# Projections of a two-layer encoder: the 64-row sample tile's high and low parts stacked as one 128-column stationary operand, and six weight slots in the two input products

## The diff under test

The high-part buffer `xt_hi` gets 64 more columns, which hold the low part of the sample tile. For the sample tile the matmuls high by high and low by high become one, with 128 stationary columns: its result has the high part's product in rows 0 to 63 of the bank and the low part's in rows 64 to 127. In the last step of the contraction it comes after the high by low matmul. Whoever reads the bank adds the two halves first: in the input products a copy and an addition (`join_halves`), in the output products a second addition. Both input products get six slots for weight pieces instead of five; the output products keep five. The rotary scratch of layer 0 goes from two buffers to one. The x1 tiles that feed the MLP keep their low part in `xt_lo`. The scratch for dynamic DMA is set to 1024 bytes.

```diff
 COLS = 512
 QUARTER = KT // 4
 W_SLOTS = 5
+IN_SLOTS = 6
...
         split = Room(nc, "", max(keep_b.at, keep_c.at))
-        xt_hi = split.take("xt_hi", [P, KT, TOK], F32R)
+        xt_hi = split.take("xt_hi", [P, KT, TOK + DEC], F32R)
         xt_lo = split.take("xt_lo", [P, KT, TOK], F32R)
+        xt = xt_hi, xt_lo
...
     def next_pieces(self, j):
 
-        return range(4 * j + W_SLOTS, min(4 * j + 4 + W_SLOTS, self.n))
...
+        return range(4 * j + self.slots, min(4 * j + 4 + self.slots, self.n))
...
             for k in range(QUARTER):
                 kk = QUARTER * q + k
                 first, last = kk == 0, kk == KT - 1
-                pe.matmul(out[0:b - a, 0:w], xt_hi[:, kk, a:b], self.hi[:, s, k, 0:w], start=first, stop=False)
-                pe.matmul(out[0:b - a, 0:w], xt_hi[:, kk, a:b], self.lo[:, s, k, 0:w], start=False, stop=False)
-                mm = pe.matmul(out[0:b - a, 0:w], xt_lo[:, kk, a:b], self.hi[:, s, k, 0:w], start=False, stop=last)
+                if t == SAMPLE:
+                    stacked = lambda: pe.matmul(out[:, 0:w], xt_hi[:, kk, SEQ:TOK + DEC], self.hi[:, s, k, 0:w], start=first, stop=last)
+                    if not last:
+                        stacked()
+                    mm = pe.matmul(out[0:b - a, 0:w], xt_hi[:, kk, a:b], self.lo[:, s, k, 0:w], start=False, stop=False)
+                    if last:
+                        mm = stacked()
+                else:
+                    pe.matmul(out[0:b - a, 0:w], xt_hi[:, kk, a:b], self.hi[:, s, k, 0:w], start=first, stop=False)
+                    pe.matmul(out[0:b - a, 0:w], xt_hi[:, kk, a:b], self.lo[:, s, k, 0:w], start=False, stop=False)
+                    mm = pe.matmul(out[0:b - a, 0:w], xt_lo[:, kk, a:b], self.hi[:, s, k, 0:w], start=False, stop=last)
             if t == NT - 1 and q < 3:
                 mm.then_inc(self.used, 1)
         mm.then_inc(self.done, 1)
...
+def join_halves(dve, link, bank, total, joined, n):
+
+
+    w = total.shape[1]
+    link(dve.tensor_copy(total, bank[DEC:2 * DEC, 0:w]))
+    dve.tensor_tensor(total, bank[0:DEC, 0:w], total, ALU.add).then_inc(joined, 1)
+    dve.wait_ge(joined, n)
+
...
+        tmp = room.take("rope_tmp", [P, 2, 8, HD], F32)
+        total = xr[:, 1, 0:COLS // P].rearrange("p k q -> p (k q)")
+        joined = c(nc.semaphore(tag + "sample_joined"))
...
                     if j == 0 and t == NT - 2:
-                        st.split_hi(act, 4)
+                        for n in range(4, IN_SLOTS):
+                            st.split_hi(act, n)
...
-                        act.wait_ge(done, g + 1)
+                        if t == SAMPLE:
+                            act.wait_ge(joined, j + 1)
+                        else:
+                            act.wait_ge(done, g + 1)
                         out = A[0:r, t, 0:A_WIDTH] if j == 0 else va[0:r, t]
-                        act.activation(out, banks[g % 8][0:r], ACT.Gelu_apprx_tanh).then_inc(evac_act, 1)
+                        src = total[0:r] if t == SAMPLE else banks[g % 8][0:r]
+                        act.activation(out, src, ACT.Gelu_apprx_tanh).then_inc(evac_act, 1)
...
-                dve.tensor_tensor(xt_lo[:, :, a:b], xr[:, t % 2, :, 0:b - a], xt_hi[:, :, a:b],
+                dve.tensor_tensor(low_part(xt, t), xr[:, t % 2, :, 0:b - a], xt_hi[:, :, a:b],
                                   ALU.subtract).then_inc(x_lo, 1)
...
-            st.split_lo(dve, 4)
+            for n in range(4, IN_SLOTS):
+                st.split_lo(dve, n)
...
-                    turn = tmp[0:r, g % 2]
+                    turn = tmp[0:r]
                     if t == NT - 1:
                         for n in st.next_pieces(j):
                             st.split_lo(dve, n)
+                    bank = banks[g % 8][0:r]
+                    if t == SAMPLE:
+                        dve.wait_ge(done, g + 1)
+                        if j in (1, 2):
+                            dve.wait_ge(evac_act, j * NT)
+                        join_halves(dve, link, banks[g % 8], total[0:r, 0:chunks[j][1]], joined, j + 1)
+                        bank = total[0:r]
...
                     if j == 2:
                         dve.wait_ge(done, g + 1)
-                        if t >= 2:
-                            dve.wait_ge(evac_dve, t - 1)
-                        src = banks[g % 8][0:r].rearrange("p (h d) -> p h d", d=HD)
+                        if t >= 1:
+                            dve.wait_ge(evac_dve, t)
+                        src = bank.rearrange("p (h d) -> p h d", d=HD)
...
-                        dve.wait_ge(evac_dve, g - 1 - 2 * NT)
-                        src = banks[g % 8][0:r, 0:P].rearrange("p (h d) -> p h d", d=HD)
+                        dve.wait_ge(evac_dve, g - 2 * NT)
+                        src = bank[:, 0:P].rearrange("p (h d) -> p h d", d=HD)
...
-                        dve.tensor_copy(vb[0:r, slot], banks[g % 8][0:r, P:2 * P]).then_inc(evac_dve, 1)
+                        dve.tensor_copy(vb[0:r, slot], bank[:, P:2 * P]).then_inc(evac_dve, 1)
...
+    def low_part(self, n):
+        t, h = divmod(n, 2)
+        a, b = tok(t)
+        if t == SAMPLE and self.stacked:
+            return self.hi[:, 4 * h:4 * h + 4, TOK:TOK + DEC]
+        return self.lo[:, 4 * h:4 * h + 4, a:b]
...
     def low(self, dve, n, freed):
         dve.wait_ge(self.hi_made, n + 1)
-        dve.tensor_tensor(self.view(self.lo, n), self.bank(n), self.view(self.hi, n), ALU.subtract).then_inc(freed, 1)
...
+        dve.tensor_tensor(self.low_part(n), self.bank(n), self.high_part(n), ALU.subtract).then_inc(freed, 1)
...
-                 "x1": Turn(nc, c, tag, "x1", A, xt_hi, xt_lo, ident, lambda n: banks[bank_number(("x1", n))])}
+        high_added = sem("resid_high_rows_added")
+        turns = {"mix": Turn(nc, c, tag, "mix", A, xt, ident, lambda n: banks[bank_number(("mix", n))]),
+                 "x1": Turn(nc, c, tag, "x1", A, xt, ident, lambda n: banks[bank_number(("x1", n))], stacked=False)}
         w1_in, w2_in = sem("w1_arrived"), sem("w2_arrived")
...
-                dve.scalar_tensor_tensor(out=A[0:r, t, j * COLS:(j + 1) * COLS], in0=xr[0:r, g % RESID], scalar=ALPHA,
-                                         in1=banks[bank_number(("out", j, t))][0:r], op0=ALU.mult, op1=ALU.add).then_inc(freed, 1)
+                out, bank = A[0:r, t, j * COLS:(j + 1) * COLS], banks[bank_number(("out", j, t))]
+                summed = dve.scalar_tensor_tensor(out=out, in0=xr[0:r, g % RESID], scalar=ALPHA, in1=bank[0:r],
+                                                  op0=ALU.mult, op1=ALU.add)
+                if t == SAMPLE:
+                    summed.then_inc(high_added, 1)
+                    dve.wait_ge(high_added, j + 1)
+                    summed = dve.tensor_tensor(out, bank[DEC:2 * DEC], out, ALU.add)
+                summed.then_inc(freed, 1)
...
-        st = Stream(nc, c, tag, room, aps["c_w_in"], chunks, done, early.pieces, early.arrived)
+        st = Stream(nc, c, tag, room, aps["c_w_in"], chunks, done, early.pieces, early.arrived, IN_SLOTS)
...
+        total = room.take("sample_total", [P, COLS], F32)
+        joined = c(nc.semaphore(tag + "sample_joined"))
...
                         dve.wait_ge(read, g)
+                    if t == SAMPLE:
+                        join_halves(dve, link, banks[g % 4], total[0:r, 0:chunks[j][1]], joined, j + 1)
+                        bank = total[0:r]
...
-    nc = bacc.Bacc("TRN2", target_bir_lowering=False, num_devices=1)
+    nc = bacc.Bacc("TRN2", target_bir_lowering=False, num_devices=1, dynamic_dma_scratch_size=1024)
```

More of the change, by code:

```diff
@@ L190, in encoder @@
         early_1 = EarlyPieces(nc, ctx, "out1_", [top_at - piece, top_at + 4 * IDX_WIDTH[0]], aps["c_w_out"], 0, COLS)
-        block_ab_in(nc, aps, split.from_here("ab_in_"), keep_b.from_here("ab_in_"), A, xt_hi, xt_lo, va, kb, vb, ident, ident_r, mhalf, ps)
+        block_ab_in(nc, aps, split.from_here("ab_in_"), keep_b.from_here("ab_in_"), A, xt, va, kb, vb, ident, ident_r, mhalf, ps)
         block_ab_mixer(nc, aps, split.from_here("ab_mix_"), A, va, kb, vb, ident, early_0, ps)
         block_layer(nc, aps, base.from_here("layer0_"), split.from_here("layer0w_"), 0, aps["x"], aps["ab_w_out"], A,
-                    xt_hi, xt_lo, ident, mhalf, x2_stored, early_0, ps, early_c)
+                    xt, ident, mhalf, x2_stored, early_0, ps, early_c)
         block_c_in(nc, aps, Room(nc, "c_in_", split.at, rank0_at), Room(nc, "c_in_scratch_", act_at, act_at + 4 * NT * D),
-                   A, xt_hi, xt_lo, kc, vc, ki, qi, wi, idx, top8, ident_r, x2_stored, early_c, ps)
+                   A, xt, kc, vc, ki, qi, wi, idx, top8, ident_r, x2_stored, early_c, ps)
         block_c_mixer(nc, Room(nc, "c_mix_", max(keep_b.at, keep_c.at), top_at - piece), A, kc, vc, ki, qi, wi, idx, top8,
@@ L201, in encoder @@
         block_layer(nc, aps, base.from_here("layer1_"), split.from_here("layer1w_"), 1, aps["x2"], aps["c_w_out"], A,
```

(84 more changed lines are left out.)

## The program it belongs to

```python
def ab_mixer(h, pos, w_in, ...):            # layer 0: w_in is 1024 x 1792, w_out 1024 x 1024
    u, va, qb, kb, vb = jnp.split(h @ w_in, AB_SPLITS, axis=-1)
    u = jax.nn.gelu(u)
    va = layer_norm(jax.nn.gelu(va), a_ln_g, a_ln_b)
...
    q = rope(qb.reshape(bsz, t, B_HEADS, HEAD_DIM), pos)
    k = rope(kb.reshape(bsz, t, B_KV_HEADS, HEAD_DIM), pos)
...
    y = jnp.concatenate([a_out, b_out], axis=-1) @ w_out

def c_mixer(h, pos, w_in, w_out, ...):      # layer 1: w_in is 1024 x 1860, w_out 1024 x 1024
    qb, kb, vb, qib, kib, wi = jnp.split(h @ w_in, C_SPLITS, axis=-1)
...
    y = o.reshape(bsz, t, C_OUT) @ w_out

# in every layer
    x = layer_norm(ALPHA * x + y, ln1_g[layer], ln1_b[layer])
    x = layer_norm(ALPHA * x + sq_relu_mlp(x, ff_w1[layer], ff_w2[layer]), ln2_g[layer], ln2_b[layer])
```

## Where the time went without the edit

| what | value |
|---|---|
| time, median of 3 runs | 2780.9 us |
| profiled execution, its own time | 2787.82 us |
| its span | 2786.1 us |
| PE busy | 2648.5 us (95%) |
| DVE busy | 1546.6 us (56%) |
| ACT busy | 924.2 us (33%) |
| layer 0 input product | from 9 us to 194 us |
| layer 0 output product | from 300 us to 413 us |
| layer 1 input product | from 1207 us to 1405 us |
| layer 1 output product | from 1883 us to 2002 us |
| PE waits for DVE's low parts (L269), 60 to 75 us | 0.3 us, once |
| the same, 110 to 180 us | 0.3 us, once |
| the same, 1225 to 1400 us | 2.7 us, twice, longest 1.5 us |
| the same, 1935 to 1960 us | 0.3 us, once |

### One profiled run, no edit

The page is one execution under the profiler, slowest core; times in us unless marked ns, Lnnn a source line. Parts: engine busy times, 40 slices in busy tenths (PEclk is TensorE's granted clock), DMA queues, the critical chain, the costliest instruction groups (busy, mean ns, idle before and its releaser), DMA issues. The chain is left out here.

```text
span 2786.1 us, 36346 instructions
## 1 busy us (share of the span) xinstructions
PE 2648.5 (95%) x14198; PEld 2326.2 (83%) x14198; DVE 1546.6 (56%) x2791; ACT 924.2 (33%) x1762; POOL 194.3 (7%) x170
## 2 busy tenths in 40 slices
PE   7999999999999999989968988899999999999997
PEld 6778789989999998878757787797899898989896
DVE  2445363444444445566889899963734445354446
ACT  3207343322222232322044555462532232313232
POOL 0300040000000000310020000000400000000004
PEclk9999999999999999989965989889999999999999
DMA  4110311101010110131100000003211110101011
GB/s 138 44 42 1 113 49 48 61 30 60 30 60 30 44 46 31 68 102 31 44 8 1 1 1 1 1 13 131 67 43 34 39 52 30 60 30 60 30 46 65
DMA packets 81279, 124.25 MB, mean 45 GB/s; under 512 B 6224, under 2 KB 54736, under 8 KB 81168
## 3 DMA queue, kind: packets, MB, share of 16 engines
q1 hardware_dynamic: 81168, 122.74, 13.3%
HBM read 110.98 MB, written 11.75 MB: 44 GB/s over the span
## 5 line engine op out<-in xcount | busy, mean ns | idle before, releaser
L1132 DVE TENSOR_TENSOR act<-psum,act 128x512 f32<-128x512 f32 x540 | 367.6, 689 | 256.0 <-PE psum L1255 253.1
L1217 PE MATMUL psum<-xt_hi,layer_w_hi 128*128 128x384 f32 (+1 forms) x1536 | 506.1, 330 | 3.2 <-DVE xt_lo L847 3.2
L1219 PE MATMUL psum<-xt_hi,layer_w_lo 128*128 128x384 f32 (+1 forms) x1536 | 505.8, 329 | 0.0
L1218 PE MATMUL psum<-xt_lo,layer_w_hi 128*128 128x384 f32 (+1 forms) x1536 | 505.6, 329 | 0.0
L1253 PE MATMUL psum<-layer_w_hi,layer_h_split 128*128 128x512 f32 x1024 | 400.0, 391 | 2.8 <-DVE layer_h_split L1120 1.6
L1254 PE MATMUL psum<-layer_w_lo,layer_h_split 128*128 128x512 f32 x1024 | 399.4, 390 | 0.0
L1255 PE MATMUL psum<-layer_w_hi,layer_h_split 128*128 128x512 f32 x1024 | 399.1, 390 | 0.0
L1120 DVE TENSOR_TENSOR layer_h_split<-layer_h_raw,layer_h_split 128x384 fp32r<-128x384 f32 (+1 forms) x192 | 98.3, 512 | 351.5 <-ACT layer_h_split L1033 351.5
L1217 PEld LDWEIGHTS psum<-xt_hi,layer_w_hi 128*128 128x128 f32 x1536 | 289.0, 188 | 4.7 <-DVE xt_lo L847 3.5
L1218 PEld LDWEIGHTS psum<-xt_lo,layer_w_hi 128*128 128x128 f32 x1536 | 288.9, 188 | 1.3
L1219 PEld LDWEIGHTS psum<-xt_hi,layer_w_lo 128*128 128x128 f32 x1536 | 289.0, 188 | 0.0
(11 more groups left out here) (215 smaller groups left out, 4155.3 us busy)
## 6 DMA issues: line engine op xcount, KB each, us to landing
layer_w_raw<-in_ff_w SPq DMA_DIRECT2D x64, 1024.0 KB, 6.2
ab_in_w_raw<-in_ab_w_in SPq DMA_DIRECT2D x12, 512.0 KB, 4.2
c_in_w_raw<-in_c_w_in SPq DMA_DIRECT2D x12, 512.0 KB, 3.6
ab_in_xt_raw<-in_xT SPq DMA_DIRECT2D x8, 512.0 KB, 3.9
layer_resid<-in_x SPq DMA_DIRECT2D x16, 256.0 KB, 2.6
x_scratch<-act SPq DMA_DIRECT2D x8, 512.0 KB, 2.6
layer_resid<-x_scratch SPq DMA_DIRECT2D x16, 256.0 KB, 2.6
out_y_prompt<-act SPq DMA_DIRECT2D x8, 512.0 KB, 2.6
```

What stands on the lines that cost most here:

```text
L1132: dve.tensor_tensor(acc, banks[4 + g % 4][0:r], acc, ALU.add).then_inc(y_read, 1)
L1217: pe.matmul(out, w1_hi[:, k, w], xt_hi[:, k, a:b], start=(k == 0), stop=False)
L1218: pe.matmul(out, w1_hi[:, k, w], xt_lo[:, k, a:b], start=False, stop=False)
L1219: mm = pe.matmul(out, w1_lo[:, k, w], xt_hi[:, k, a:b], start=False, stop=(k == KT - 1))
```

## Timing with the edit

Run time stayed within half a per cent, down by 0.39%.

The changed kernel takes 2772.89 us, the median of 10 runs (2769.0 to 2778.8), beside 2785.26 us for the kernel before (10 runs, 2778.16 to 2791.19). The ratio is 0.9961 with a 95% interval of 0.9947 to 0.9974, which is 10.9 us off 2785.26 us (7 to 15 us); the two medians are 12.4 us apart. The time lies 0.9 us above the upper end of the forecast range, and the gain is 10.9 us where 17.6 us were forecast. The forecast started from 2780.9 us, the median of the first three runs of the kernel before; ten runs put it at 2785.26 us, 4.4 us higher.

What follows compares the result with a forecast made beforehand. TensorE was taken to bound the kernel in all four projections. The terms 20.5 - 2.4 - 3.5 + 3.0 = 17.6 us off 2780.9 us gave 2763 us, with 2754 to 2772 us expected.

Steps and rivals of the forecast that it cites:

- matmul time saved: All four projections: ten chunks of 512 columns save 18.4 us at the sample tiles, narrow ones about 2.1 us, together 20.5 us.
- the chunk changes of the output products: Second chunk's last weight piece comes just in time, so about 1.2 of 1.84 us is lost at each of two, 2.4 us.
- exposed VectorE work: End of each projection: two 0.67 us operations after each input product, one after each output product, about 3.5 us in all.
- waits ended by the sixth slot: Input products: waits between chunks of 0.3, 0.3 and 2.7 us end, giving back about 3 us.
- The direction: Whole kernel: 0.92 to faster by over 0.3%, 0.06 to within 0.3%, 0.02 to slower by over 0.3%.
- the price of a tile: Each sample tile loses 8 of 24 matmuls per chunk at 0.23 us, with 128 stationary columns at the same distance.
- the starting point: Whole kernel before the change: taken as 2780.9 us, from which 17.6 us were to come off.
- the added VectorE work: All projections: it hides behind other tiles and is exposed only at each projection's end, about 3.5 us in all.
- The chain: Output products, second chunk's last weight piece: split, load of 3.67 us, split; it starts only 0.46 us earlier.
- The end: End of each output product: one exposed VectorE operation on 64x512, 0.67 us.
- The rival of the forecast: VectorE's additions queue at all twelve sample tiles (17 us), TensorE's clock falls in output products; near 2786 us, no separate chance.

## Afterwards

### Why the prediction was wrong

The forecast was 2763 us, 17.6 us off: 20.5 us of matmul time saved, less 2.4 us at the chunk changes of the output products and 3.5 us of exposed VectorE work, plus 3.0 us of waits ended by the sixth slot. Measured was a ratio of 0.9961, 10.9 us (7 to 15 us). The direction was right and the price of a tile too; the gain went missing where TensorE is handed its work. A smaller part of the miss in the time itself is the starting point: the forecast took 2780.9 us from three runs, and ten runs of the same kernel gave 2785.26 us. Two terms were also added up too kindly. Six exposed operations of 0.67 us are 4.0 us and not 3.5, and a chunk change that keeps 0.46 of 1.84 us loses 1.4 us and not 1.2; with both the gain would have been 16.7 us.

**The main cause.** The saved matmul time is real, and about half of it turned into waits where TensorE is handed weights, banks or operands. By the forecast's terms the four projections were to get 17.3 us shorter; in the profile of the changed kernel they got 9.4 us shorter. The layer 1 input product fell 6.1 us short and the two output products 2.8 us together, while the layer 0 input product gained 1.0 us more. Whether stacking gains anything is decided by the weight slots. With stacking alone (five slots everywhere) the kernel took 1.0024 of the time before (1.0008 to 1.004), slower by 6.7 us; with the sixth slot alone in the input products 1.0009 (0.9995 to 1.0023); with both 0.9961 (0.9947 to 0.9974).

**The price of a stacked tile** was right. Forecast were 8 matmuls of 0.23 us, 1.84 us for a tile. A sample tile took 5.52 us and takes 3.69 us, although half of its weight loads are now full ones: a load of 64 columns takes 134 ns and one of 128 columns 188 ns in the trace, both under the 0.23 us of a matmul. The Trainium skill says in "TensorE: Matmul & The Clock Gate", section "LDWEIGHTS (loading the stationary operand)", that a load's time goes by its columns alone, in proportion. The trace agrees that more columns take longer, but not in proportion: twice the columns took 1.4 times as long.

**The layer 0 input product** was about right: 5.7 us by the forecast's terms (three tiles of 1.84 us and a narrow one of 0.95 us, 0.6 us of ended waits, 1.4 us of exposed additions), 6.7 us in the trace. The wait behind its last tile grew by 0.9 us (1.43 to 2.28 us) where 1.4 us were forecast.

**The layer 1 input product** was the largest miss: by the same terms 8.0 us, and 1.9 us in the trace. The step that failed is that the sixth slot would only take waits away, 2.7 us of them here, and that the added VectorE work would hide behind other tiles. The kernel before, then the changed kernel (timeline, idle time before and releaser in brackets):

```profile
1248.20 0.50 PE L288 MATMUL psum<-c_in_w_hi,xt_hi 128*128 128x512 f32 x1 [1.54 <-DVE c_in_w_lo L269]
...
1359.78 0.50 PE L288 MATMUL psum<-c_in_w_hi,xt_hi 128*128 128x512 f32 x1 [1.11 <-DVE c_in_w_lo L269]
```

```profile
1217.62 0.49 DVE L385 TENSOR_TENSOR c_in_rope_tmp<-psum,c_in_rope_table 128x320 f32<-128x320 f32 x1 [5.69 <-DMA c_k_idx<-in_cache_c_idx]
...
1219.36 0.41 PE L300 MATMUL psum<-c_in_w_hi,xt_hi 128*128 128x324 f32 x1 [1.39 <-DVE c_w_idx L1641]
...
1249.26 1.50 PE L1676 MATMUL psum<-ident_r,n_scratch_k_idx_split_hi 128*128 128x128 f32 x11 [2.04 <-ACT n_scratch_k_idx_split_hi L1586]
1250.68 0.79 PE L300 MATMUL psum<-c_in_w_hi,xt_hi 128*128 128x512 f32 x1
1251.28 0.63 PE L301 MATMUL psum<-c_in_w_lo,xt_hi 128*128 128x512 f32 x1
...
1350.24 0.50 PE L300 MATMUL psum<-c_in_w_hi,xt_hi 128*128 128x512 f32 x1 [1.23 <-DVE c_in_w_lo L272]
```

First, one more weight piece goes out ahead of the cache loads, VectorE waits for the caches before it reads its first bank (16.9 us after TensorE's start instead of 14.1 us), and TensorE finds no free bank at the fifth tile (1.39 us; 2.9 us in the kernel with the slot alone). Second, TensorE reaches the transposes of the index keys sooner, but the keys need the sample tile of the first chunk, and VectorE makes them only after it has split four weight pieces and joined the halves; that wait is 2.04 us, and the matmuls behind it are 0.4 to 0.6 us apart instead of 0.23 us for some 2 us, about 1.3 us lost. Third, of the two waits that the slot was to end only the first went; the one in the last chunk stayed (1.11 and 1.23 us). With the lost time at the lower clock these are four items, 1.4, 2.0, 1.3 and 1.2 us, and make 5.9 us of the 6.1 us that are missing. The wait behind the last tile grew by 1.45 us (3.30 to 4.75 us), as forecast. With the cache loads and the keys moved ahead the waits for a bank and for the keys went, and this product was 7.8 us shorter than before in its profile; that this equals the 8.0 us of the forecast is in part luck, as a wait that the forecast had ended was still there (1.06 us). The total of that kernel did not fall with it (0.9961, 0.9941 to 0.998), so in the total this part is not shown.

**The output products** were to keep 1.8 us each and kept 0.5 and 0.3 us. The chain was read rightly: the last weight piece of the second chunk is set by a split, a load and a split that take 8.4 us before and 8.6 us after, and TensorE's wait for it grew from nothing to 1.5 us in layer 0 and from 0.3 to 1.8 us in layer 1, where a loss of 1.2 us each was forecast. With a sixth slot there too that wait was gone, each product was about 2 us shorter and the kernel took 0.9943 (0.9922 to 0.9964) of the time before. The end was forecast too cheap: 0.7 us for one addition, about 1.7 us in the trace. The first MLP product needs the normalised last tiles, so TensorE waits 1.1 us for the layer norm's offset and 2.2 us for the low part, instead of 0 and 1.6 us. Leaving the addition out gave back 0.8 us of it; that the rest is lost because the chain of the layer norm does not start sooner is argued and not shown. With stacking taken out of the output products the kernel took 0.9965 (0.9953 to 0.9977) of the time before, no different from the kernel with it.

**The sixth slot** was forecast at 3.0 us and stacking at the rest. The two cannot be added: going from five to six slots is worth 0.63% (17.5 us; some 12 to 23 us, an estimate from the two intervals) when tiles are stacked and nothing that can be measured when they are not. The forecast used the lengthening of the wait where slots run short only for the output products, and gave no price to what the slot itself delays.

**The rival of the forecast** was that VectorE's additions stand in line at all twelve tiles and that longer waits let the clock fall, to 2786 us. The additions did not stand in line at all twelve: layer 0's input product kept its whole gain. The clock did fall behind some of the waits, and stacking without the sixth slot came out on that side, slower than before.

### What to carry to other kernels

Before a saving on the busiest engine is booked, ask at each place where that engine is handed something whether the supplier had time to spare: here a chain of split, load and split that already arrived just in time took 1.5 of the 1.8 us saved at it. A faster stage and a deeper buffer for its inputs belong together and must be priced together, and the deeper buffer's extra load must not be queued ahead of something that is wanted sooner. Compare stretch by stretch when an untouched stretch of the kernel varies by more than the effect that is looked for.

### What the runs showed of the hardware

The mixer of layer 1, whose code is the same in all kernels here, took from 466 to 480 us in the profiled executions, and its length goes with the granted clock (0.82 to 0.77 over the stretch). Windows view of that stretch in the kernel without stacking in the output products, in the kernel before and in the one with keys and caches first:

```profile
1399.80:1867.00 467.20, 396.78 (x2623) 348.02 (x2623) 421.80 (x894) 264.36 (x626) 38.43 (x24) 0.82 0.02 5
```

```profile
1408.30:1882.90 474.60, 409.10 (x2622) 360.38 (x2622) 422.47 (x894) 264.94 (x625) 38.28 (x24) 0.79 0.02 5
```

```profile
1395.30:1875.00 479.70, 419.09 (x2622) 369.04 (x2622) 422.41 (x894) 263.72 (x626) 38.43 (x24) 0.77 0.02 6
```

VectorE does the same 422 us of work in all three, and TensorE's busy time goes from 397 to 419 us. The two ends are 12.5 us apart, more than the change is worth. Runs of one and the same kernel spread as far: with stacking and five slots everywhere they took from 2782.65 us, at a granted clock of 0.958 over the whole run, to 2795.87 us, at 0.947. So a single run says little here.

Waits that look alike are not always followed by a fall of the clock. In the kernel before, TensorE waits 1.59 us for the last low part at the end of the output product in both layers. The windows view of the 4 us behind that wait, in layer 0 and in layer 1:

```profile
425.20:429.20 4.00, 3.97 (x19) 3.97 (x20) 1.12 (x2) 2.65 (x6) 0.00 (x0) 0.66 0.76 262
2014.90:2018.90 4.00, 3.96 (x26) 3.97 (x27) 1.12 (x2) 2.79 (x7) 0.00 (x0) 1.00 0.72 266
```

The granted clock was 0.66 in one and 1.00 in the other, with matmuls of 320 columns 0.27 us apart at the lower level and 0.15 us at the higher. The changed kernel, with waits of 1.1 and 2.2 us there, had 0.65 and 0.59 behind them. So the fall in layer 1 is one that the kernel before did not have in its profile, and the program behind it took 1.5 us longer than in the kernel before. In the kernel with five slots a wait of 2.21 us was followed by matmuls at full pace and one of 3.41 us by some five microseconds at 0.43 us a matmul, which is the lower of the two levels, 1.2 GHz. The Trainium skill says in "TensorE: Matmul & The Clock Gate", section "What's actually happening", that the slow clock is the default and activity releases it; the trace agrees in so far as each fall named here begins at an idle stretch or within 1.3 us behind it and ends while TensorE is busy; the waits that no fall followed (1.59 us in layer 1, 2.21 us with five slots) show that an idle stretch alone does not tell.
